# Decays and values of a recurrence two steps ahead, and one more expert tile beside the ring

### Which function is being tuned?

```python
def rwkv7_recurrence(r, w, k, v, a, b):
    def step(state, inp):                     # per head, 256 steps, 8 heads of 64
        sa = einsum('bhij,bhj->bhi', state, a_t)
        state = state * w_t + sa * b_t^T + v_t * k_t^T
        return state, einsum('bhij,bhj->bhi', state, r_t)
...
def even_mixer(h, ...):
    u = h @ w_in
    m = u_rw + (token_shift(u_rw) - u_rw) * mu
    r, k, v, dw, da, dg = split(m)
    ...
    y = rwkv7_recurrence(r, decay, k, v, -kk, kk * a)
    y = layer_norm_per_head(y) * ln_g + ln_b
    o_rw = (y + bonus) * g
    o_pool = multiscale_pool(u_pool, pool_w, pool_scale)
    return concatenate([o_rw, o_pool]) @ w_out
...
def hier_moe(h, ...):                         # 32 experts, 2 per token, every one is loaded
    y = sum over chosen e: gate_e * (silu(h @ w_gate[e]) * (h @ w_up[e])) @ w_down[e]
```

### What does the change do?

- Head pair 0's decays, factors and `past` products are put ahead of the mixing of the values (`mix(8)`, `mix(10)`); the other pairs' decays and values start two steps ahead (`EVERY * hp - 2`), their factors one step after that, and only the two `past` products (`through`) stay where the pair's start was.
- TensorE waits for each operand of a pair's first products by itself (`ready`), where it waited for all of them. The third group (`C`) of both halves shares a bank.
- One spread (`h.O`) moves a step earlier, two spreads read the copies and not the bank.
- ScalarE's variance and the use of its result come one step later.
- The arena takes a third expert tile (`u0_1`); in the second mixture of experts it waits for `odd av3`. The router's weights of that stage go to the constants' area and wait for `odd roped1`. The slots of the last expert tiles are reordered.
- The gathered tokens (`XGs`) move to `HT`; the transposed features for the rare overflow path are made in that path (not shown).

```diff
     def aside(self, sem):
...
-                for i in range(2):
-                    at = NA - 2 * SLOT + i * SLOT
-                    out[f"{st}_" + ("g0_3", "u0_0")[i]] = (self.AR[:, at:at + SLOT], sem(f"s_{st}_{i}"), done)
-                r = self.CS_T[:, 1440:1728] if st == "moe0" else self.AR[:, 12300:12588]
-                out[st + "_r"] = (r, sem(f"s_{st}_r"), done if st == "moe1" else None)
+                heads = "odd av3" if done == "odd z3" else done
+                for name, at, when in (("g0_3", NA - 2 * SLOT, done), ("u0_0", NA - SLOT, done), ("u0_1", NA - 3 * SLOT, heads)):
+                    out[f"{st}_{name}"] = (self.AR[:, at:at + SLOT], sem(f"s_{st}_{name}"), when)
+                r, when = (self.CS_T[:, 1440:1728], None) if st == "moe0" else (self.CS_T[:, 0:288], done and "odd roped1")
+                out[st + "_r"] = (r, sem(f"s_{st}_r"), when)
...
     # even_pe, chunks(hp)
+            def ready(x):
+                if hf == 0:
+                    pe.wait_ge(*K.after(f"even {x}{hp}"))
             p = bank(K, pe, nm + "A")
-            if hf == 0:
-                pe.wait_ge(*K.after(f"even chunks{hp}"))
+            ready("bF")
...
+            ready("kF")
...
     # even_act
+    decays(0)
     proj(2)
...
-        a.wait_ge(*K.after(f"even logs{hp}"))
-        a.activation(s.PV, s.PV, ACT.Exp, scale=-decay).then_inc(*S.up(f"even beside{hp}"))
...
+        if hp:
+            decays(hp)
+            yield
+            yield
         yield
         yield
...
+        yield
         a.wait_ge(*K.after(f"even var{hp}"))
...
-    staggered((EVERY * hp, chunks(hp)) for hp in range(4))
+    staggered((max(EVERY * hp - 2, 0), chunks(hp)) for hp in range(4))
...
     # even_dve
-    mix(8)
-    mix(10)
-    own()
...
+    v.tensor_copy(b.I2, b.i2).then_inc(*S.up())
+    decays(0)
+    factors(0)
+    through(0)
+    mix(8)
+    own()
+    values(0)
+    mix(10)
+    own()
...
+        if hp:
+            decays(hp)
+            values(hp)
+            yield
+            factors(hp)
+            yield
+            through(hp)
+        yield
         yield
...
-    staggered([(EVERY * hp, chunks(hp)) for hp in range(4)] + [(3, pooled())])
+    staggered([(max(EVERY * hp - 2, 0), chunks(hp)) for hp in range(4)] + [(3, pooled())])
```

More of the change, by code:

```diff
@@ L251, in __init__ @@
             elif name == f"moe1_g{NE // 4 - 1}_0":
-                order, turn = [1, 3, 4, 2, 0, 5, 1, 2, 0, 4, 5, 3], 0
+                order, turn = [2, 0, 1, 3, 4, 5, 2, 0, 1, 4, 5, 3], 0
             elif i == first:
@@ L686, in moe_bufs @@
     b = norm_bufs(K, st)
-    buf = Area(K.AR, b.end, s5_top())
+    buf = Area(K.AR, b.end, NA - 3 * SLOT)
     b.L = buf(2, 36)
@@ L695, in moe_bufs @@
     b.SQs = [buf(2, 4, CAP) for _ in range(2)]
-    b.XGs = [buf(8, 4 * CAP) for _ in range(2)]
+    b.XGs = [K.HT[:, i:i + 4, :].rearrange("p a (b c) -> p (a b) c", b=2) for i in (0, 4)]
     b.SG = [buf(512) for _ in range(2)]
@@ L760, in turn_act @@
     scale_act(K, a, st, 1)
[L763 to L782, removed]
 def moe_pe(K, pe, st):
@@ L855, in moe_pe @@
             gather(q + 1)
-        if q == 1:
-            features_pe(K, pe, st)
         ys = [bank(K, pe, f"{st} y{q}{n}") for n in range(2)]
@@ L898, in moe_act @@
         a.activation(b.SC[u], half2(K.banks[f"{st} sT{q}"][:, 0:256]), ACT.Copy).then_inc(*S.up(f"{st} sT{q} read"))
-        if q == 1:
-            features_act(K, a, st)
         next(beside, None)
@@ L1101, in over_end @@
     e.wait_ge(dve, 3 * NE)
-    e.wait_ge(act, NE)
-    e.wait_ge(pe, 8 * NE)
+    e.wait_ge(act, 8 + NE)
+    e.wait_ge(pe, 1 + 8 * NE)
 def over_pe(K, pe, st, l, flag, hint):
@@ L1108, in over_pe @@
     with over_path(K, pe, st, "pe", flag, hint):
+        xn = norm_bufs(K, st).xn
+        for k in range(8):
+            for t in range(2):
+                r = pe.transpose(K.ps[:, k // 2, k % 2 * 256 + t * 128:k % 2 * 256 + t * 128 + 128],
+                                 xn[:, t, k * 128:(k + 1) * 128], K.par("ident", 0, 128))
+        r.then_inc(done, 1)
+        pe.wait_ge(act, 8)
         for e in range(NE):
@@ L1132, in over_act @@
     with over_path(K, a, st, "act", flag):
+        a.wait_ge(pe, 1)
+        for k in range(8):
+            a.activation(K.HT[:, k, :], K.ps[:, k // 2, k % 2 * 256:k % 2 * 256 + 256], ACT.Copy,
+                         scale=K.par("g_" + st, k)).then_inc(done, 1)
         for e in range(NE):
-            a.wait_ge(pe, 8 * e + 4)
+            a.wait_ge(pe, 8 * e + 5)
             if e:
@@ L1145, in over_dve @@
         for e in range(NE):
-            v.wait_ge(act, e + 1)
+            v.wait_ge(act, e + 9)
             v.tensor_tensor(b.hi, K.ps[:, 4:8, 0:256], b.sg, MUL).then_inc(done, 1)
             for t in range(2):
-                v.wait_ge(pe, 8 * e + 6 + 2 * t)
+                v.wait_ge(pe, 8 * e + 7 + 2 * t)
                 v.scalar_tensor_tensor(out=K.X[:, t, :], in0=K.ps[:, 2 * t:2 * t + 2, :].rearrange("p n d -> p (n d)"),
@@ L1160, in over_sp @@
             q, j = e // 4, e % 4
-            if e:
-                sp.wait_ge(pe, 8 * e)
+            sp.wait_ge(pe, 8 * e + 1)
             for part, dst in ((0, b.wg), (4, b.wu), (8, b.wd)):
@@ L1184, in even_bufs @@
     b.M = buf(14, 256)
-    b.LD, b.AA, b.GG, b.KK = (buf(4, 256) for _ in range(4))
-    b.OT, b.YT = buf(8, 256), buf(4, 256)
+    b.OT = buf(8, 256)
+    b.LD, b.aa_at, b.AA, b.GG, b.KK, b.YT = buf(4, 256), buf.at, *(buf(4, 256) for _ in range(4))
     b.R, b.K2, b.VV = b.M[:, 0:4, :], b.M[:, 4:8, :], b.M[:, 8:12, :]
@@ L1189, in even_bufs @@
     base = buf.at
-    b.U, b.TMP, b.TM2 = buf(18, 256), buf(4, 256), buf(4, 256)
+    b.U = buf(18, 256)
     buf.at = base
@@ L1194, in even_bufs @@
     one.PT, one.PV, one.AHRH = buf(256), buf(256), buf(2, 256)
-    one.bh_at, one.bh = buf.at, buf(256)
+    one.SS = buf(256)
+    b.kh, one.BS, one.CS, one.VS = (buf(256) for _ in range(4))
+    shared = [buf(512)]
     b.i2_at, b.I2 = buf.at, buf(64)
-    b.kh, one.BS, one.CS, one.VS = (buf(256) for _ in range(4))
     one.B6 = buf(6, 512)
-    shared = [buf(512) for _ in range(4)]
+    late = buf.at
+    b.TMP, b.TM2 = buf(4, 256), buf(4, 256)
+    buf.at = late
+    shared += [buf(512) for _ in range(3)]
     one.late = [buf(512) for _ in range(4)]
@@ L1204, in even_bufs @@
     two.PT, two.PV, two.VS = b.R[:, 0, :], b.K2[:, 0, :], b.VV[:, 0, :]
-    two.bh_at, two.bh = 14 * 256 + 12 * 256, b.KK[:, 0, :]
+    two.SS = b.KK[:, 0, :]
     two.BS, two.CS = b.AA[:, 0, :], b.LD[:, 0, :]
@@ L1213, in even_bufs @@
         s.ah, s.rh = s.AHRH[:, 0, :], s.AHRH[:, 1, :]
-        s.QS, s.SS = c4(s.PV), c4(s.bh)
+        s.QS, s.SS = c4(s.PV), c4(s.SS)
         s.PV4, s.BS, s.CS, s.VS, s.LRB, s.LRK = (c4(x) for x in (s.PT, s.BS, s.CS, s.VS, s.LRB, s.LRK))
@@ L1331, in bi @@
             def bi(c):
-                at = s.bh_at + (2 * hf + c) * 64
+                at = b.aa_at + hp * 256 + (2 * hf + c) * 64
                 d = b.i2_at - at
                 return K.AR[:, at:at + 2 * d].rearrange("p (x d) -> p x d", x=2)[:, :, 0:64]
+            def ready(x):
+                if hf == 0:
+                    pe.wait_ge(*K.after(f"even {x}{hp}"))
             p = bank(K, pe, nm + "A")
-            if hf == 0:
-                pe.wait_ge(*K.after(f"even chunks{hp}"))
+            ready("bF")
             pair(pe, h.bF, ar, lambda c: p[:, c * 128:(c + 1) * 128].rearrange("p (x n) -> p x n", x=2))
+            ready("kF")
             pair(pe, h.kF, ar, lambda c: p[:, 256 + c * 128:384 + c * 128].rearrange("p (x n) -> p x n", x=2)).then_inc(
@@ L1342, in chunks @@
             p1 = bank(K, pe, nm + "B")
+            ready("aF")
             pair(pe, h.aF, bi, lambda c: p1[:, c * 128:(c + 1) * 128].rearrange("p (x n) -> p x n", x=2))
+            ready("vF")
             split(pe, [[(h.vF[:, c, :], b.i2)] for c in range(2)], lambda c: p1[:, 256 + c * 64:320 + c * 64])
+            ready("bPF")
             split(pe, [[(h.bPF[:, c, :], b.i2)] for c in range(2)], lambda c: p1[:, 384 + c * 64:448 + c * 64]).then_inc(
                 *S.up(nm + "B"))
+        p2 = bank(K, pe, f"even C{hp}")
+        pe.wait_ge(*K.after(f"even kPF{hp}"))
         for h, hf, nm in halves:
-            p2 = bank(K, pe, nm + "C")
-            split(pe, [[(h.kPF[:, c, :], b.i2)] for c in range(2)], lambda c: p2[:, c * 64:(c + 1) * 64]).then_inc(
-                *S.up(nm + "C"))
+            r = split(pe, [[(h.kPF[:, c, :], b.i2)] for c in range(2)],
+                      lambda c: p2[:, (2 * hf + c) * 64:(2 * hf + c + 1) * 64])
+        r.then_inc(*S.up(f"even C{hp}"))
         yield
@@ L1519, in even_act, with decays @@
                          scale=K.par("pool_scale", g + gg)).then_inc(*S.up(f"even p{g} read"))
+    decay = math.exp(-0.5)
+    def decays(hp):
+        s = b.sets[hp % 2]
+        a.wait_ge(*K.after(f"even logs{hp}"))
```

(68 more changed lines are left out.)

### Where does the old version spend its time?

One profiled execution on the slowest core, in us unless ns is written; L12 is line 12 of the kernel. 1 busy time (PEld: TensorE's weight loads), 2 busy tenths in 40 slices (PEclk: granted clock), 3 DMA queues, 4 the chain that ended last, 5 costly groups with the idle time before them and its releaser, 6 DMA issues.

```text
span 2715.9 us, 37536 instructions
## 1 busy us (share of the span) xinstructions
PE 2311.1 (85%) x16430; PEld 1755.8 (65%) x16430; DVE 1263.2 (47%) x1914; ACT 941.1 (35%) x1382; POOL 2.4 (0%) x8
## 2 busy tenths in 40 slices
PE   8887866666688866666799999999999999999999
PEld 6675321211275421221299999989979999989997
DVE  2565321212185311111156568765545656866554
ACT  3123200000114100000145557745444455764543
POOL 0000000000000000000000000000000000000000
PEclk9988988888899988888899999999999999999999
DMA  6101999999916799999944453454444435334452
GB/s 276 62 1 43 419 428 428 428 427 428 427 41 250 328 428 428 428 427 427 423 159 163 152 186 128 153 186 174 183 171 162 180 132 189 144 130 170 172 186 101
DMA packets 47818, 663.18 MB, mean 244 GB/s; under 512 B 5280, under 2 KB 5536, under 8 KB 7584
## 3 DMA queue, kind: packets, MB, share of 16 engines
q1 hardware_dynamic: 47072, 657.39, 60.2%
q0 software_dynamic: 576, 3.32, 0.3%
HBM read 659.64 MB, written 1.05 MB: 243 GB/s over the span
## 4 chain that ended last, share of the span: by engine, by line
PE 56%; DMA 29%; ACT 7%; DVE 6%; issue 2%; SPq 0%; DVEq 0%; ACTq 0%
DMA ring<-w_dram 29%; PE ps L2376 7%; PE ps L2377 7%; PE ps L2378 7%; PE ps L1836 4%; PE ps L1249 2%; PE ps L841 2%; PE ps L2629 2%; PE ps L2630 2%; PE ps L2631 2%; ACT r L2353 2%; PE ps L868 2%; PE ps L3229 1%; PE ps L3231 1%; PE ps L3230 1%
## 5 line engine op out<-in xcount | busy, mean ns | idle before, releaser
L2364 DVE TENSOR_TENSOR r<-ring,r 128x1024 fp32r<-128x1024 f32 (+1 forms) x392 | 505.0, 1301 | 346.0 <-ACT r L2353 345.4
L2376 PE MATMUL ps<-r 128*128 128x256 f32 x2112 | 608.5, 288 | 15.8 <-DVE arena L2963 5.7
L2377 PE MATMUL ps<-r 128*128 128x256 f32 x2112 | 598.8, 284 | 0.0
L2378 PE MATMUL ps<-r 128*128 128x256 f32 x2112 | 598.6, 283 | 0.0
L2353 ACT ACTIVATE r<-ring 128x1024 fp32r<-128x1024 f32 (+1 forms) x392 | 429.5, 1116 | 269.3 <-PE ps L2378 132.0
L841 PE MATMUL ps<-ring,arena 128*32 128x512 f32 x1984 | 301.0, 739 | 208.4 <-DMA ring<-w_dram 205.2
L2376 PEld LDWEIGHTS ps<-r 128*128 128x128 f32 x2112 | 405.8, 192 | 23.4 <-issue 7.3
L2377 PEld LDWEIGHTS ps<-r 128*128 128x128 f32 x2112 | 406.2, 192 | 0.2
L2378 PEld LDWEIGHTS ps<-r 128*128 128x128 f32 x2112 | 406.0, 192 | 0.0
L841 PEld LDWEIGHTS ps<-ring,arena 128*32 128x32 f32 x1984 | 62.6, 123 | 436.1 <-DMA ring<-w_dram 218.8
L1048 DVE TENSOR_TENSOR arena<-ps,arena 128x512 f32<-128x512 f32 x16 | 11.1, 691 | 477.7 <-PE ps L841 477.7
(11 more groups left out here) (435 smaller groups left out, 3437.0 us busy)
## 6 DMA issues: line engine op xcount, KB each, us to landing
ring<-w_dram SPq DMA_DIRECT2D x305, 2048.0 KB, 23.7
arena<-w_dram SPq DMA_DIRECT2D x4, 2048.0 KB, 21.6
ring<-w_dram SPq DMA_DIRECT2D x4, 1024.0 KB, 5.0
cst<-w_dram POOLq DMA_DIRECT2D x2, 973.0 KB, 7.8
x<-x_dram SPq DMA_DIRECT2D x1, 1024.0 KB, 6.3
ring<-w_dram SPq DMA_DIRECT2D x2, 512.0 KB, 14.2
out_dram<-x SPq DMA_DIRECT2D x4, 256.0 KB, 2.0
ring<-w_dram SPq DMA_DIRECT2D x1, 768.0 KB, 14.9
```

The lines of the kernel that those rows point to most:

```text
L2364: v.tensor_tensor(lo, w, hi.bitcast(F32), SUB).then_inc(*S.up(f"lo {s}", *(["free " + name] if last else [])))
L2376: pe.matmul(out, hi[:, k, :], K.HH[:, k, :], start=k == 0, stop=False)
L2377: pe.matmul(out, hi[:, k, :], K.HL[:, k, :], start=False, stop=False)
L2378: r = pe.matmul(out, lo[:, k, :], K.HH[:, k, :], start=False, stop=k == 7)
```

### How fast was the old version?

| What | Value |
| --- | --- |
| median of 3 runs | 2713.42 us |
| profiled execution: own time, span | 2717.73 us, 2715.9 us |
| PE busy (share of the span) | 2311.1 us (85%) |
| DVE busy | 1263.2 us (47%) |
| ACT busy | 941.1 us (35%) |
| chain that ended last | PE 56%, DMA 29%, ACT 7%, DVE 6% |
| even mixer's recurrence, by the timeline | first product at 100.46 us, last pair done at 263.27 us |
| first mixture of experts' loads | from 263.27 us |
| second mixture of experts' loads | from 835.62 us |

### What was predicted before the run?

The prediction took the recurrence's chain through the engines, then the expert loads at full DMA share, as the bound; 20 us from the recurrence, 4.9 and 1 us from the mixtures of experts make 26 us less, 2687 us, range 2678 to 2698.

### Faster or slower?

New time over old: 0.9883, so faster.

The changed kernel takes 2683.36 us (median of 4 runs, 2681.57 to 2684.93) against 2714.36 us before (4 runs); the ratio is 0.9883 with a 95% interval of 0.9866 to 0.9901, that is 27 to 36 us less. The time lies in the range.

| Mark | before, us | after, us | difference |
| --- | --- | --- | --- |
| first product of pair 0 | 100.46 | 91.06 | -9.4 |
| first expert tile that waits for the last pair | 263.27 | 232.95 | -30.3 |
| second mixture of experts, load of the router's weights | 835.62 | 804.03 | -31.6 |
| first product of the hybrid layer | 1358.53 | 1322.61 | -35.9 |
| span | 2715.9 | 2679.8 | -36.1 |

A forecast was written before the change was run, and what follows sets the result against it.

The forecast's parts named there:

- the other pairs' factors: Even mixer, pairs 1 to 3: early decays and factors gain 10 us of 13.5 us TensorE idles ahead of first products.
- What the recurrence gains, all behind it gains: First mixture of experts' loads wait for the last head pair, so they and all behind move forward by the recurrence's gain.
- Pair 0 early: Even mixer: pair 0's decays and factors move into VectorE's gaps of 5.24 and 5.22 us, gaining 8 of 9.13 us.
- the variance: Even mixer: the later variance takes a wait for ScalarE's square root out of the chain, an estimated 2 us.
- The third expert tile: Second mixture of experts: tile fills a load gap, steady loads one 2.1 MB tile shorter, 4.9 us; first mixture 1 us.
- The other side: Early decays and factors lengthen older pairs' chains beyond the savings, new slot order delays first hybrid layer: about 2722 us; slower 0.04.

### Why was the prediction right, and where its sum was wrong?

The forecast was 26 us less, and 31 us were measured (27 to 36 us). The main cause of the outcome is the even mixer's recurrence, which ended 30.3 us earlier (263.27 to 232.95 us); the forecast had 20 us for it. About half of it is TensorE's clock: with nothing but idle time filled by products of no use, the kernel before ended its recurrence 14.3 us earlier, with every wait kept (one run). The other 16.0 us lie between that run and the changed kernel, and 9.3 us of them are the earlier first product of head pair 0 (100.31 to 91.06 us). That the time fell into the range is in part luck: what the forecast priced too high, the other pairs' factors, and what it left out, the PSUM banks and the clock, worked against each other.

- **What the recurrence gains, all behind it gains.** Right. The loads of the first mixture of experts started 30.3 us earlier and ran at a DMA share of 1.00 again, and the second mixture's loads came 31.6 us earlier.
- **Pair 0 early.** The forecast counted 8 of the 9.13 us that TensorE stood idle ahead of the first pair's products, for moving that pair's decays and factors into gaps of VectorE. Right, slightly small. TensorE's first product came 9.4 us earlier, and with this part alone put back the recurrence ended 10.0 us later (one run). Of the 9.4 us the move itself gives 6.5 us: with it put back the first product came at 97.61 us and not at 100.46 us. The other 2.9 us are still there then; TensorE waits for the first spread alone, which points to the waits for each operand by itself, a part without a term in the sum.
- **The other pairs' factors.** The forecast took 13.5 us of TensorE's idle time (2.32, 5.60 and 5.59 us) for waits of pairs 1 to 3 for their factors and counted 10 us as gained by computing these two steps ahead. This step failed, in its rows and in its size. Two of the three waits, of 5.60 and 5.59 us, were not ahead of a pair's first products but ahead of X1, a late step of the older pair, and what X1 waited for was ScalarE's copy of the step before it, G2. In ScalarE's program, ahead of that copy, stood the new pair's exponentials, waiting for VectorE's scan, and the logarithm and exponential of the variance of the pair before, with a table load each. Its timeline before:

```profile
166.14 0.83 ACT L1529 ACTIVATE ring<-ps 128x256 f32<-128x256 f32 x2 [0.51 <-PE ps L1249]
168.56 0.42 ACT L1532 ACTIVATE arena<-arena 128x256 f32<-128x256 f32 x1 [1.59 <-DVE arena L1593]
...
169.61 1.28 ACT L1576 ACT_TABLE_LOAD   x1
170.90 0.47 ACT L1576 ACTIVATE arena<-ps,pp 128x256 f32<-128x256 f32 x1
171.39 1.28 ACT L1579 ACT_TABLE_LOAD   x1
172.69 0.42 ACT L1579 ACTIVATE arena<-arena 128x256 f32<-128x256 f32 x1
173.01 0.64 ACT L1529 ACTIVATE ring<-ps 128x256 f32<-128x256 f32 x2
```

  G2's products ended at 167.9 us; their copies began at 173.01 us, and X1 at 173.47 us. The trace named VectorE as X1's releaser, whose spreads ended shortly before (172.93 us), but X1 waits for none of these: what it needs of VectorE was done at 166.98 us. With the idle time filled the trace named ScalarE. After the change the copies come first (151.26 us) and the logarithm behind them:

```profile
151.26 0.83 ACT L1536 ACTIVATE ring<-ps 128x256 f32<-128x256 f32 x2 [1.85 <-PE ps L1238]
152.11 1.28 ACT L1584 ACT_TABLE_LOAD   x1
```

  Either half of the cure does most of it: with the decays put back the recurrence ended 4.3 us later, with the variance put back (in a kernel that also lost the third expert tile, in a later stage) 1.0 us later, and TensorE's wait was then 2.07 us and 1.72 us. The forecast had priced the decays at 10 us and the variance, with no row behind it, at 2 us. The variance gives less than its 1.72 us because the wait moves: with it late, TensorE waits 2.08 us and not 0.38 us ahead of M, a later step.
- **Not in the sum: the PSUM banks.** In each of pairs 1 to 3, products of the pair's second half waited 2.85 us for a bank whose last reader was VectorE, and the older pair's products stood behind them. With the old order of the banks and readers alone put back the recurrence ended 8.6 us later and the kernel took 2693.54 us, 10.2 us more than changed.
- **Not in the sum: the clock.** Ahead of a wait of 5.6 us the granted clock was 1.00; behind it the next products ran at half of it. Windows before:

```profile
166.00:170.00 4.00, 1.88 (x15) 1.63 (x14) 3.30 (x11) 2.19 (x6) 0.00 (x0) 1.00 0.00 0
170.00:174.00 4.00, 0.53 (x2) 0.56 (x3) 3.93 (x8) 3.61 (x6) 0.00 (x0) 0.71 0.00 0
174.00:178.00 4.00, 4.00 (x20) 3.79 (x18) 2.95 (x8) 0.00 (x0) 0.00 (x0) 0.50 0.00 0
```

  A granted clock of 0.50 is the lower of the two levels, 1.2 GHz of 2.4. So such a gap cost its own length and then the stretched products behind it, in a chain where everything waits for them. Not every gap did: behind the 2.85 us of pair 1 the 8 rows took 2.08 us, behind those of pairs 2 and 3 1.16 us, and for pair 2 the clock stayed at 1.00 (186.4 to 190 us). Over the recurrence the clock was 0.87 before, 0.98 after, and 1.00 with the idle time filled. The Trainium skill says the same of the engine in "TensorE: Matmul & The Clock Gate", section "What's actually happening": "the default state is throttled, and activity releases the throttle". The traces agree with it, 0.87 with the gaps and 1.00 with them filled.
- **The third expert tile.** The forecast had 4.9 us for the second mixture of experts and 1 us for the first. Right in kind, a little large. The second mixture's stage took 518.6 us and not 522.9 us, and with the tile and its order of slots taken out (in the kernel that also had the variance put back, in an earlier stage) 522.6 us. Over all traces it is 518.6 to 520.8 us in the four kernels with the tile and 522.6 to 523.3 us in the four without it, so 2 to 5 us. From the recurrence's end to the second mixture's first load it was 1.3 us less.
- **The other side.** The forecast's strongest way to a slower kernel was that early decays lengthen the older pair's chain by more than they save, and that the new order of slots delays the hybrid layer. Neither came true: with the decays put back the recurrence ended 4.3 us later, and the hybrid layer's first product came 35.9 us earlier.

The parts put back one at a time (10.0, 8.6, 4.3 and 1.0 us) add up to 23.9 of 30.3 us. Three of these runs lost clock too (0.93, 0.92 and 0.95 over windows of the recurrence, against 0.98), so the 14.3 us of the clock do not come on top. Parts that cure the same wait hide one another when each is put back alone, as the decays and the variance do. The waits for each operand by itself were not tried alone, and what the rest is made of stays open.

### What carries over to other kernels?

In a chain that hops between engines, price a gap of TensorE at its length and at what the clock costs behind it, read from the rows there; products of no use in the gaps of the old kernel tell the two apart, if they stand ahead of the wait and not behind it (the same five fillers behind the wait gained nothing at the recurrence's end, 263.32 against 263.27 us). Ahead of a sum over waits, check each row's releaser against the order of the engine that feeds it: a copy that stands behind somebody else's logarithm looks like a wait for VectorE. And where banks are handed out in turn, look for a product that waits for the last of several readers of what its bank held before.

### What was not expected of the hardware?

- Behind an idle gap of 5.60 us the granted clock was 0.50 and no longer 1.00, and 8 rows of 128x128 products took 2.05 us (2.08 us behind one of 2.85 us) instead of 1.16 us; with the gaps filled, the recurrence of the kernel before was 14.3 us shorter although 43 more rows of products ran in its windows.
- A table load of ScalarE took 1.28 us, and the function behind it began 1.29 us after the load's start (169.61 to 170.90 us). The Trainium skill, "ScalarE: Activation LUTs", section "What ACT_TABLE_LOAD costs", has about 1283 ns for the load, with which the trace agrees, and about 2.66 us for a switch with the drain. By that, as an estimate, the two switches ahead of the copy of G2 would have cost 5.3 us; here they cost 2.6 us, and the measurement decides.
